# Hybrid decoder layer on eight cores: weight granules of the 64-token projections multiplied as plain fp32 in two column halves, without the hi/lo split

## The edit

Only the K/V, v and memory granules are still split. A granule of the 64-token projections is multiplied as plain fp32: the stationary operand is 128 x 64 fp32 activations, the moving operand is the raw granule, and k-steps alternate between the two column halves (even k into output rows 0 to 63, odd k into rows 64 to 127). For q, u, merge, pb and pa the finished block is transposed with the identity and VectorE adds the two halves with a reduction, after which ScalarE applies the function for u and merge; for the others the small matmuls with two stacked identities do it as before. Attention's P V has the values as the stationary operand and the transposed probabilities moving, so that its result comes out transposed; each branch is scaled afterwards by its coefficient, spread over partitions by a matmul, and the compressed branch's scale goes into its probabilities ahead. The activations' hi/lo pairs go, and the ring has 8 + 5 + 4 slots for 7 + 4 + 1 + 4.

```diff
 
 GRAN = plan()
 STEP = {g: s for s, g in enumerate(GRAN)}
-SPLIT = {s: i for i, s in enumerate(s for s, g in enumerate(GRAN) if g[0] not in ("raw", "memx"))}
+SPLIT = {s: i for i, s in enumerate(s for s, g in enumerate(GRAN) if g[0] in ("kv", "v", "mem"))}
 SPLIT_STEP = list(SPLIT)
 
-PARTS = {s: 4 if s in (0, 1, len(GRAN) - 1) else 1 for s in SPLIT_STEP}
+PARTS = {s: 4 if s in (0, 1) else 1 for s in SPLIT_STEP}
 SPLIT_BEFORE = {s: sum(PARTS[r] for r in SPLIT_STEP[:i]) for s, i in SPLIT.items()}
...
 KV0 = [STEP["kv", n, 0] for n in range(12)]
 KV_LAST = KV0[-1]
 MEM_LAST = STEP["mem", 7, 0]
-SLOTS, MORE, LAST_MORE = 7, 4, 4
-RING = SLOTS + MORE + 1 + LAST_MORE
-FROM_H, FROM_OUTPUT, FROM_MEMORY = KV_LAST + SLOTS, STEP["mix", 0, 0] + SLOTS + MORE, MEM_LAST + SLOTS + MORE + 1
-FIRST_USE = list(range(SLOTS)) + [FROM_H + i for i in range(MORE)] + [FROM_OUTPUT] + [FROM_MEMORY + i for i in range(LAST_MORE)]
+SLOTS, MORE, LAST_MORE = 8, 5, 4
+RING = SLOTS + MORE + LAST_MORE
+FROM_H, FROM_MEMORY = KV_LAST + SLOTS, MEM_LAST + SLOTS + MORE
+FIRST_USE = list(range(SLOTS)) + [FROM_H + i for i in range(MORE)] + [FROM_MEMORY + i for i in range(LAST_MORE)]
 A0, SPACING = KV_LAST + 2, 2
 MEMX_AT = {A0 + 16: 0, A0 + 20: 1}
...
 PAIRED = STEP["gt", 2, 0]
 PAIR_END = len(GRAN) - 2
-PAIR_SLOTS = [(11, 9), (7, 8), (10, 2), (4, 5), (6, 0), (3, 1), (12, 13), (14, 15)]
+ALONE = [9]
+PAIR_SLOTS = [(10, 8), (11, 12), (5, 6), (7, 0), (1, 2), (3, 4), (13, 14), (15, 16)]
 SLOT, PREV, TURN, LANDED = [], [], [], []
...
 BETWEEN_LAST = max(s for s in range(TO_MEMX) if SLOT[s] == BETWEEN)
-AHEAD, HI_SLOTS = 3, 4
+AHEAD, HI_SLOTS = 3, 3
...
 S_AT, P_AT, X_AT = tiles_at(0), tiles_at(1), tiles_at(2)
 T_AT, E_AT, V_AT = tiles_at(3), tiles_at(4), tiles_at(5)
-O_AT = {s: t // 2 for s, t in tiles_at(6).items() if t % 2}
-TURN_AT = {s: t // 2 for s, t in tiles_at(7).items() if t % 2}
-OUT_AT = {s: t // 2 for s, t in tiles_at(8).items() if t % 2}
-assert max(OUT_AT) < STEP["pa", 0, 1]
+C_AT, O_AT = tiles_at(3), tiles_at(6)
+assert max(O_AT) < STEP["pa", 0, 1]
...
         x_all = at("x_all", [P, DK, T], F32, R)
-        st_a = at("st_a", [P, DK, 2, OWN], F32R, ST)
-        st_b = at("st_b", [P, DK, 2, OWN], F32R, ST + 8 * KIB)
+        st_a = at("st_a", [P, DK, OWN], F32, ST)
+        st_b = at("st_b", [P, DK, OWN], F32, ST + 8 * KIB)
...
         def summed4(b):
             return summed(b).rearrange("p (k t) -> p k t", t=OWN)
+
+        def halves():
+            return bank[2].rearrange("p (k w t) -> p k t w", w=2, t=OWN)
 
...
                             sp.wait_ge(used, max(USED[q] for q in PREV[s:s + 2]))
                             sp.dma_start(raw_pair[SLOT[s]], stream[name][n // 2]).then_inc(landed[SLOT[s]], 16)
                         return
-                    if s == FROM_OUTPUT:
-                        sp.wait_ge(merged_done, 4)
-                    elif s == FROM_GATING:
+                    if s == FROM_GATING:
                         sp.wait_ge(ob_done, 1)
                     elif s in FIRST_USE and s >= FROM_MEMORY:
...
 
                 def moving(s, name, j, k4):
 
-                    w_hi, w_lo = weights(s)
+                    pe.wait_ge(landed[LANDED[s][0]], LANDED[s][1])
                     n, kn = BLOCK_NO[name, j], 4 * KSTEPS[name]
                     if k4 == 0 and n >= 2:
                         pe.wait_ge(acc_read, n - 1)
                     ready(name, j, k4)
                     for i in range(4):
-                        if i >= 1:
-                            split_ready(s, i)
-                        k = 4 * k4 + i
-                        st = st_of[name][:, k].rearrange("p w t -> p (w t)")
-                        pe.matmul(acc((name, j)), st, w_hi[:, 512 * i:512 * i + 512], start=k == 0, stop=False)
-                        mm = pe.matmul(acc((name, j)), st, w_lo[:, 512 * i:512 * i + 512], start=False, stop=k == kn - 1)
+                        k, c = 4 * k4 + i, i % 2
+                        mm = pe.matmul(acc((name, j))[OWN * c:OWN * c + OWN], st_of[name][:, k], raw[SLOT[s]][:, 512 * i:512 * i + 512],
+                                       start=k < 2, stop=k >= kn - 2)
                     mm.then_inc(used, 1)
 
...
                         old = SUMS[j - 1]
                         pe.wait_ge(act_read if old[0] in BY_ACT else dve_read, READ_NO[old])
                     for i in range(4):
-                        mm = pe.matmul(summed(b)[:, OWN * i:OWN * i + OWN], sb[j % 2][:, P * i:P * i + P], ii, start=True, stop=True)
+                        part = slice(P * i, P * i + P)
+                        if b[0] in TURNED:
+                            mm = pe.transpose(bank[2][:, part], sb[j % 2][:, part], ident)
+                        else:
+                            mm = pe.matmul(summed(b)[:, OWN * i:OWN * i + OWN], sb[j % 2][:, part], ii, start=True, stop=True)
                     mm.then_inc(sums_done, 1)
 
                 def square_sums(b):
...
                             rows = slice(HD * e, HD * e + HD)
                             mm = pe.matmul(bank[3 + e], q_t[rows, q0:q0 + 2].rearrange("p b t -> p (b t)"), keys[b][rows, pair], start=True, stop=True)
                         mm.then_inc(scores_made, 1)
-                    if s in TURN_AT:
-                        pe.wait_ge(o_read, TURN_AT[s] + 1)
-                        pe.transpose(bank[7][:, 3 * P:4 * P], o_tile[:].rearrange("p e d -> p (e d)"), ident).then_inc(o_turned, 1)
                     if s in V_AT:
 
                         u = V_AT[s]
                         pair, b, q0, t0 = unit_of(u)
                         pe.wait_ge(kept, u + 1)
+                        if u:
+                            pe.wait_ge(o_read, u)
                         if b == 0:
-                            if u:
-                                pe.wait_ge(o_read, u // 2)
-                        elif u > 1:
-                            pe.wait_ge(oa_done, u // 2)
+                            for e in range(2):
+                                d = slice(P * pair + HD * e, P * pair + HD * e + HD)
+                                pe.matmul(bank[7][HD * e:HD * e + HD, 0:P], vc[:, d], prob_ct[:, P * (t0 + e):P * (t0 + e) + P], start=True, stop=True)
+                        for c in range(4):
+                            for e in range(2):
+                                d = slice(P * pair + HD * e, P * pair + HD * e + HD)
+                                pe.matmul(bank[7][HD * e:HD * e + HD, P * (1 + b):P * (2 + b)], vals[b][:, c, d],
+                                          prob_t[:, u % 2, T * e + P * c:T * e + P * c + P], start=c == 0, stop=c == 3)
+                        pe.wait_ge(coef_done, u + 1)
                         for e in range(2):
-                            d = slice(P * pair + HD * e, P * pair + HD * e + HD)
-                            if b == 0:
-                                pe.matmul(bank[7][:, HD * e:HD * e + HD], prob_ct[:, P * (t0 + e):P * (t0 + e) + P], vc[:, d], start=True, stop=True)
-                            made = bank[7][:, P * (1 + b) + HD * e:P * (1 + b) + HD * e + HD]
-                            for c in range(4):
-                                mm = pe.matmul(made, prob_t[:, u % 2, T * e + P * c:T * e + P * c + P], vals[b][:, c, d], start=c == 0, stop=c == 3)
+                            mm = pe.matmul(bank[7][HD * e:HD * e + HD, 3 * P:4 * P], coef[:, u, e:e + 1].broadcast_to([P, HD]), ident, start=True, stop=True)
                         mm.then_inc(pv_made, 1)
                     if s in T_AT:
...
-                                act.activation(q_t[:, at4], summed4(b), ACT.Copy, scale=-HD ** -0.5).then_inc(act_read, 1)
-                            if b == ("u", 1):
-                                act.wait_ge(cmp_made, 2)
-                            if b[0] == "u":
-                                act.activation(u_t[:, at4], summed4(b), ACT.Gelu_apprx_tanh).then_inc(act_read, 1)
-                            if b[0] == "merge" and b not in BY_EXP:
-                                act.activation(gate_of(b[1]), summed4(b), ACT.Sigmoid).then_inc(act_read, 1)
-                            if b in BY_EXP:
-                                act.activation(gate_of(b[1]), summed4(b), ACT.Exp, scale=-1.0).then_inc(act_read, 1)
-                            if b[0] == "gt":
-                                if b[1] >= 2:
-                                    act.wait_ge(ff_done, b[1] - 1)
-                                act.activation(silu[:, b[1] % 2], summed4(b), ACT.Silu).then_inc(act_read, 1)
+                            if b[1] >= 2:
+                                act.wait_ge(dve_read, READ_NO["up", b[1] - 2])
+                            act.activation(silu[:, b[1] % 2], summed4(b), ACT.Silu).then_inc(act_read, 1)
+                    for b in BEND_AT.get(s, []):
+                        act.wait_ge(dve_read, READ_NO[b])
+                        what = u_t[:, 4 * b[1]:4 * b[1] + 4] if b[0] == "u" else gate_of(b[1])
```

(127 more changed lines are left out.)

68 lines of the change are left out of this document (31 added, 37 removed).

## The program it belongs to

```python
h = rmsnorm(x, norm_mix_g[l])
proj = h @ w_in[l]
q, kv, nsa_g, u, v, merge_g = jnp.split(proj, split_points, axis=-1)
...
kc = compress_blocks(kv[:, :, 0], ...)
vc = compress_blocks(kv[:, :, 1], ...)
nsa_gates = jax.nn.sigmoid(nsa_g.reshape(b, s, NSA_HEADS, 3))
o_a = nsa_attention(q, kc, vc, kv[:, :, 2], kv[:, :, 3], kv[:, :, 4], kv[:, :, 5], nsa_gates)
# nsa_attention returns g_cmp*o_cmp + g_slc*o_slc + g_win*o_win, all causal
o_b = spatial_gating(jax.nn.gelu(u), jax.nn.gelu(v), sgu_ln_g[l], sgu_ln_b[l], sgu_ws[l], sgu_b[l])
g = jax.nn.sigmoid(merge_g).reshape(b, s, N_BRANCHES, D_MODEL)
merged = g[:, :, 0] * (o_a @ w_proj_a[l]) + g[:, :, 1] * (o_b @ w_proj_b[l])
x = x + merged @ w_mix_out[l]
...  # cross-attention of rmsnorm(x, norm_cross_g) over 256 memory tokens, 4 heads, then w_mo
x = x + mo @ w_mo[l]
hf = rmsnorm(x, norm_ffn_g[l])
gt, up = jnp.split(hf @ w_ffn_in[l], 2, axis=-1)
x = x + (jax.nn.silu(gt) * up) @ w_ffn_out[l]
return rmsnorm(x, norm_final_g)
```

## Baseline

| | us |
|---|---|
| median of 3 runs | 904.26 (903.47 to 956.87) |
| the profiled execution, its own time | 903.12 |
| its span, slowest core | 901.3 |
| spans of the 8 cores | 895.1 to 901.3 |
| TensorE matmul busy | 783.3 (87%) |
| TensorE weight loads busy | 629.8 (70%) |
| VectorE busy | 690.1 (77%) |
| ScalarE busy | 578.2 (64%) |
| GpSimd busy | 63.5 (7%) |

### Profiler output for the unedited kernel

One profiled execution on the slowest core, in us unless ns is written; L12 is line 12 of the kernel. 1 busy time (PEld: TensorE's weight loads), 2 busy tenths in 40 slices (PEclk: granted clock), 3 DMA queues, 4 the chain that ended last, 5 costly groups with the idle time before them and its releaser, 6 DMA issues.

```text
span 901.3 us, 9839 instructions; the slowest of 8 cores (895.1 to 901.3 us)
## 1 busy us (share of the span) xinstructions
PE 783.3 (87%) x3884; PEld 629.8 (70%) x3884; DVE 690.1 (77%) x547; ACT 578.2 (64%) x483; POOL 63.5 (7%) x57
## 2 busy tenths in 40 slices
PE   3899999999999998899999999777768787787775
PEld 2688888887887787789888777555546565565554
DVE  4899634467668888998975999777877777777785
ACT  5873344445658777856756898666666666656664
POOL 0133004000000086000000000000000000000000
PEclk9999999999999997999999999999999999999998
DMA  8997665979989996999999999999999999999990
GB/s 262 337 320 241 208 221 183 306 246 296 316 261 309 343 334 213 323 337 338 337 332 327 337 333 335 337 338 337 337 337 340 340 347 337 340 340 341 341 315 37
DMA packets 30574, 273.96 MB, mean 304 GB/s; under 512 B 3520, under 2 KB 4032, under 8 KB 4800
## 3 DMA queue, kind: packets, MB, share of 16 engines
q1 hardware_dynamic: 29232, 271.14, 90.4%
q10 hardware_dynamic: 1296, 2.18, 0.8%
HBM read 272.78 MB, written 0.52 MB: 303 GB/s over the span
## 4 chain that ended last, share of the span: by engine, by line
PE 46%; DMA 30%; DVE 14%; ACT 6%; issue 3%; SPq 0%; ACTq 0%
DMA ring<-w_gt 14%; DMA ring<-w_out 14%; DVE lo L952 10%; PE banks L517 9%; PE banks L518 8%; PE banks L541 6%; PE banks L543 6%; PE banks L542 6%; ACT hi L764 4%; DMA ring<-w_kv 2%; PE banks L554 2%; PE banks L705 2%; PE banks L605 2%; DVE m_parts L1122 1%; PE banks L684 1%
## 5 line engine op out<-in xcount | busy, mean ns | idle before, releaser
L952 DVE TENSOR_TENSOR lo<-ring,hi 128x2048 fp32r<-128x2048 f32 (+1 forms) x257 | 565.9, 2233 | 133.8 <-ACT hi L764 131.9
L764 ACT ACTIVATE hi<-ring 128x2048 fp32r<-128x2048 f32 (+1 forms) x257 | 467.8, 1848 | 210.0 <-PE banks L543 73.8
L517 PE MATMUL banks<-hi,st_b 128*128 128x512 f32 x416 | 175.2, 421 | 46.8 <-ACT hi L764 31.0
L518 PE MATMUL banks<-lo,st_b 128*128 128x512 f32 x416 | 168.5, 405 | 0.0
L517 PEld LDWEIGHTS banks<-hi,st_b 128*128 128x128 f32 x416 | 81.5, 196 | 83.3 <-ACT hi L764 42.1
L517 PE MATMUL banks<-hi,ff_st 128*128 128x512 f32 x176 | 75.6, 429 | 31.7 <-DVE lo L952 19.0
L518 PEld LDWEIGHTS banks<-lo,st_b 128*128 128x128 f32 x416 | 81.7, 196 | 15.1
L517 PE MATMUL banks<-hi,st_a 128*128 128x512 f32 x208 | 86.2, 414 | 5.2 <-DVE lo L952 5.1
L541 PE MATMUL banks<-h_hi,hi 128*128 128x512 f32 x192 | 76.2, 397 | 14.2 <-DVE h_lo L956 14.2
L518 PE MATMUL banks<-lo,st_a 128*128 128x512 f32 x208 | 83.2, 400 | 0.0
L542 PE MATMUL banks<-h_lo,hi 128*128 128x512 f32 x192 | 75.7, 394 | 0.0
(11 more groups left out here) (195 smaller groups left out, 827.1 us busy)
## 6 DMA issues: line engine op xcount, KB each, us to landing
ring<-w_out SPq DMA_DIRECT2D x21, 2048.0 KB, 41.1
ring<-w_gt SPq DMA_DIRECT2D x18, 2048.0 KB, 40.8
ring<-w_up SPq DMA_DIRECT2D x18, 2048.0 KB, 40.8
ring<-w_merge SPq DMA_DIRECT2D x32, 1024.0 KB, 11.3
ring<-w_mix SPq DMA_DIRECT2D x16, 1024.0 KB, 14.5
ring<-w_kv SPq DMA_DIRECT2D x12, 1024.0 KB, 8.5
ring<-w_v SPq DMA_DIRECT2D x8, 1024.0 KB, 24.1
ring<-w_q SPq DMA_DIRECT2D x8, 1024.0 KB, 9.8
```

Source lines behind the costliest of these rows:

```text
L517: pe.matmul(acc((name, j)), st, w_hi[:, 512 * i:512 * i + 512], start=k == 0, stop=False)
L518: mm = pe.matmul(acc((name, j)), st, w_lo[:, 512 * i:512 * i + 512], start=False, stop=k == kn - 1)
L764: act.activation(hi[i % HI_SLOTS][:, part], raw[SLOT[s]][:, part], ACT.Copy).then_inc(hi_done, 1)
L952: dve.tensor_tensor(lo[SLOT[s]][:, part], raw[SLOT[s]][:, part], hi[i % HI_SLOTS][:, part].bitcast(F32), ALU.subtract).then_inc(lo_done, 1)
```

## Forecast, written ahead of the run

TensorE was taken to bound the kernel to about 265 us, the weight stream from about 370 us. 904 - 8 - 3 - 6 + 2 was given as about 888, with a little more 886 us, range 868 to 902.

## On the chip

New time over old: 0.978, so faster.

The changed kernel took 883.56 us (median of 10; the kernel before 902.82 us, median of 10, beside it): 0.978 of the time before, 95% interval 0.9765 to 0.9797, so 19 us or 2.2% less. The profiled execution took 889.02 us, with a span of 887.2 us on its slowest core. In some executions of any of these kernels a pair of cores or a die is slowed as a whole (up to 933.82 us here, and 956.87 us for the kernel before); ratios leave these out, and the first four experiments, on a chip that did so in nearly every execution, are read only on cores that kept their pace.

What follows compares the result with a forecast made beforehand.

Steps and rivals of the forecast that it cites:

- Emptying the two engines buys nothing in the late stage: From about 370 us on the weight stream sets the pace, so relieving VectorE and ScalarE there gains nothing.
- The dip: Around 340 to 370 us, where the stream fell to 213 GB/s: most of 8.4 us comes back, say 8.
- The tail: After the stream stops near 881 us: without rounding and subtracting the last granules and their backlog, about 6 us less.
- TensorE's granule: Ahead of the last K/V granule: 1.7 us plus some 0.2 for filling, against 1.84; at most 2 us added.
- The ring slot: One more slot ahead of the last K/V granule gives 3 us of the slice at 261 GB/s.
- little more: Slices after 265 us: a further unspecified gain, taking the forecast from about 888 to 886 us.
- The rival: Column halves don't overlap: a granule takes 3.4 us against the stream's 3.1, time near 1,020 us; slower given 0.11.

Runs made afterwards that it cites:

- the first four experiments: Changed kernel with unused rounding and subtraction put back everywhere (930.62 us), for merge, pb, pa (912.2), for the last projection (908.47); or one early ring slot fewer (899.93).

## Review

### Why the prediction was right in sum, and where its terms were off

The prediction was 886 us (868 to 902) for a kernel that then took 883.56 us; the kernel before took 902.82 us. It put the gain on the relief of VectorE and ScalarE from splitting weights into hi and lo, at two places: a dip in the weight stream around 340 to 370 us, and the tail behind the stream's end. The main cause is that relief. With 16 ring slots and four hi buffers, as many as the kernel before has, and the rounding and subtraction put back unused, the changed kernel took 897.2 us where the kernel before took 896.37 us on the same chip (ratio 1.0022, 1.0011 to 1.0032); with the same slots and no rounding or subtraction it took 885.78 us (0.9852, 0.9809 to 0.9896). So the relief is worth 15 us, give or take 4, of the some 16 us that the change gave on that chip (0.9826). All the rest of the change (plain products in column halves, sums of halves, turned attention) gives nothing while the engines still carry the split: 1.0022. It is what makes the split unnecessary.

**"Emptying the two engines buys nothing in the late stage": right.** There the weight stream sets the pace in both kernels, at some 340 GB/s in nearly every slice; VectorE's busy time fell from 690 to 191 us and ScalarE's from 578 to 181 us, for 2% of the time. TensorE still waits, now for DMA and no longer for ScalarE and VectorE.

**The dip: mechanism right, term too small.** The prediction gave 8 us for a dip of the weight stream to 213 GB/s. Putting the split back for the granules of that stage alone brought the dip back (228 GB/s in a slice), with VectorE's subtractions at 2.3 us and ScalarE's roundings at 1.9 us filling it. But the term was taken as bytes missed in one slice, where it is a delay of TensorE that lasts: with the split put back for all granules, in a ring of 16 slots, TensorE was busy 46 to 48 of the 60 us from 340 to 400 us, without it 60 of 60. The memory granules ended at 485 to 488 us with it and at 459 and 462 us without, and only behind them do four more slots open. On the eight cores with the split the stream ended at 870 to 875 us; on the two cores that kept the full clock without it, at 853 and 857 us. That is some 18 us for the 8 forecast. That the late opening of the slots carries the delay to the end is read from these times; no run opened them earlier.

**What ate the surplus: not foreseen.** From 340 to 500 us TensorE was granted only 0.81 of the full clock on at least one pair of cores, in every traced execution in which the granules up to there weren't split. There the same program finished 844 passes in those 160 us where a core at 1.00 finished 968; then the ring ran full and the stream fell to 241 GB/s in a slice. In the profiled execution that core took 887.2 us and the quickest 872.7 us; in a second one six cores took 864 to 871 us and the pair at 0.81 took 879 and 875 us. The metric is the slowest core, so about 8 us (878.7 - 870.6) of the gain was given back in the latter. The kernel with 16 slots and no split says the same: the one execution in which no core's mean clock was under 0.957 took 876.42 us, the others that count 884.02 to 886.91 us. The undersized dip and the unforeseen clock cancelled, so it is luck that the sum came out within 3 us.

Why the clock falls stays open. The kernel before, with TensorE busy 148 to 150 of the 160 us, had 0.96 or 0.97 on all eight cores, and the kernel with the split put back, busy 142 to 144 us, had 0.95 to 0.98. That looks as if the missing pauses were the cause, but they aren't enough: with all but a block's last product in one column half, so that products hardly ever run side by side, TensorE was busy for all of the 160 us on all eight cores and kept the full clock, in the one execution taken (745 to 768 passes for 968). That it takes both, two products side by side and no pause, would fit these runs; none isolates it.

**The tail: right way, too large.** The forecast was 6 us less between the stream's end and the end of the kernel. From the stream's end to the copy of the last block it was 9.4 us with the split and 6.5 us without, in the mean of eight cores: some 3 us. Between the kernel before (9.6 to 14.3 us, mean 11.1) and the kernel after (4.5 to 8.5 us, mean 6.1) it was 5 us. The stream's end itself was read 3 to 4 us late, at 881 us: most of the 37 GB/s in the last slice is the store of the result, and the stream ends near 877.5 us on that core (256 GB/s from 870 to 880 us, 16 from 880 to 890 us).

**TensorE's granule: sign wrong, small.** The forecast was 1.9 us for 1.84 and up to 2 us later at the end of the K/V stage. A granule took 1.7 us: the passes of the two halves overlap, and the 0.2 us allowed for filling don't show between granules. The last K/V product started at 258.3 to 261.3 us on the eight cores, for 264.2 to 266.6 us before, some 5 us earlier. It didn't shorten the kernel by itself: with the split put back this start stayed early (259.9 to 262.1 us), and the kernel took as long as the kernel before.

**The ring slot: 3 us forecast, 2.3 us measured.** With one slot fewer the kernel took 0.9852 of the kernel before, for 0.9826 (0.9812 to 0.9841) with it. The intervals overlap; among executions in which some cores had the lower clock it may be up to 5 us.

**The sum.** 904 - 8 - 3 - 6 + 2 is 889, where the prediction has 888, and the "little more" that takes it to 886 has no term of its own.

**The rival.** That products in different column halves don't overlap was the strongest way to the other side, priced at 1,020 us. With all k-steps but a block's last in one half the kernel took 1074.94 us, a granule 3.65 us with the last pass's way out. The condition didn't hold. Its price was too low by 55 us: TensorE was busy for 1,046 of the 1,073 us of the slowest core, so all its other work adds to the time.

### What to carry to other kernels

Where a transfer sets the pace, an engine's load is worth only the waits it causes at the stages with no slack and in the tail; price those stages, and follow such a delay up to the event that opens the next buffers, not only through the slice in which it shows. Plain fp32 products with 64 rows of output cost no more than the hi/lo pairs of fp32r products here when two column halves alternate (1.7 us a granule for 1.84), and twice as much in one half (3.4 us). When TensorE gets denser on all cores, look at each core's granted clock: the slowest pair may give part of the gain back.

### What the runs showed of the hardware

- Two plain fp32 products (128 rows, 512 columns, 64 stationary columns) in different column halves take the time of one: 16 passes in 3.65 us; in the same half 8 passes take 3.65 us.
- The granted clock had a level of 0.81 of full speed that held for pairs of cores from 340 to about 500 us (2 and 3 in one run, 6 and 7 in another, 0 to 5 in a third), while the remaining cores had 0.98 to 1.00, those of the same die too where only one of its pairs was at 0.81. In one execution of the kernel before a whole die had a mean of 0.80 to 0.81, and the time was 953.81 us.
- TensorE busy without a pause kept the full clock on all eight cores for 100 us of K/V products (100 to 200 us), and for the 160 us from 340 to 500 us in the one execution in which nearly all products ran one at a time.
